# The opening of a hybrid decoder step: x blocks loaded first, w_in without a ring, first units accumulated block by block

**Trace summary.** How to read it: one execution, slowest core, us unless ns; L and a number is a source line. 1 busy time by engine, 2 the same in 40 slices (tenths; PEclk the granted TensorE clock), 3 DMA queues, 4 the chain that set the end, 5 groups by cost and what they waited for, 6 DMA issues and landing times. The chain is left out here.

```text
span 1485.6 us, 23111 instructions
## 1 busy us (share of the span) xinstructions
PE 1341.1 (90%) x8141; PEld 1088.9 (73%) x8141; DVE 717.0 (48%) x1274; ACT 714.4 (48%) x1337; POOL 428.2 (29%) x416
## 2 busy tenths in 40 slices
PE   5699999999994799999999899999964999999987
PEld 1389999999993567777777677777742666666655
DVE  1622332323323776766676566666316245444443
ACT  3534444454232566666666475756753232333322
POOL 1020111101113234343434243434325333333310
PEclk9699999999996999999999999999985899999999
DMA  9541121202114000000000000000036765665620
GB/s 368 205 134 47 51 74 51 66 30 69 31 36 159 5 8 5 16 4 17 5 16 4 14 8 12 8 9 8 11 86 232 211 189 181 170 162 183 186 70 31
DMA packets 86825, 117.75 MB, mean 79 GB/s; under 512 B 17720, under 2 KB 69221, under 8 KB 84544
## 3 DMA queue, kind: packets, MB, share of 16 engines
q1 hardware_dynamic: 67704, 72.65, 17.3%
q0 software_dynamic: 3456, 25.17, 4.6%
q10 hardware_dynamic: 15568, 18.65, 3.7%
HBM read 90.70 MB, written 25.98 MB: 79 GB/s over the span
## 5 line engine op out<-in xcount | busy, mean ns | idle before, releaser
L1101 POOL TENSOR_TENSOR pt_lo<-pt,pt_hi 128x512 fp32r<-128x512 f32 (+2 forms) x160 | 171.3, 1070 | 259.3 <-ACT pt_hi L1005 259.0
L1004 ACT ACTIVATE pt<-att_ps_s 128x512 f32<-128x512 f32 (+1 forms) x320 | 170.3, 532 | 147.3 <-PE att_ps_s L1260 79.1
L1161 DVE TENSOR_REDUCE mx<-att_ps_p 128x1 f32<-128x512 f32 (+2 forms) x300 | 177.4, 607 | 95.7 <-PE att_ps_p L1230 76.1
L108 PE MATMUL front_ps_u<-h_hi,w_hi 128*128 128x256 f32 x768 | 220.3, 287 | 0.0
L109 PE MATMUL front_ps_u<-h_lo,w_hi 128*128 128x256 f32 x768 | 217.0, 283 | 0.0
L110 PE MATMUL front_ps_u<-h_hi,w_lo 128*128 128x256 f32 x768 | 215.5, 281 | 0.0
L1172 DVE TENSOR_TENSOR pt_lo<-pt,pt_hi 128x512 fp32r<-128x512 f32 (+1 forms) x160 | 122.0, 763 | 98.5 <-ACT pt_hi L1005 96.8
L1005 ACT ACTIVATE pt_hi<-att_ps_s 128x512 fp32r<-128x512 f32 (+1 forms) x320 | 169.4, 529 | 0.0
L110 PEld LDWEIGHTS front_ps_u<-h_hi,w_lo 128*128 128x128 f32 x768 | 145.4, 189 | 0.0
L108 PEld LDWEIGHTS front_ps_u<-h_hi,w_hi 128*128 128x128 f32 x768 | 144.5, 188 | 0.5
L109 PEld LDWEIGHTS front_ps_u<-h_lo,w_hi 128*128 128x128 f32 x768 | 144.3, 188 | 0.5
(11 more groups left out here) (325 smaller groups left out, 2603.8 us busy)
## 6 DMA issues: line engine op xcount, KB each, us to landing
x_rows<-in_x_prompt_dram SPq DMA_DIRECT2D x32, 512.0 KB, 4.2
ada<-in_ada_w_dram SPq DMA_DIRECT2D x8, 1024.0 KB, 13.1
out_dram<-y ACTq DMA_DIRECT2D x16, 512.0 KB, 8.6
w_raw<-in_w_in_dram SPq DMA_DIRECT2D x8, 976.0 KB, 8.5
ada_gate<-in_ada_w_dram POOLq DMA_DIRECT2D x8, 512.0 KB, 5.3
pool_scratch<-mixed SPq DMA_DIRECT2D x32, 128.0 KB, 1.9
gate_att_scratch<-gate_a SPq DMA_DIRECT2D x16, 256.0 KB, 2.4
att_scratch<-o_cols SPq DMA_DIRECT2D x32, 128.0 KB
```

Of the source, the lines that this page charges most:

```text
L108: pe.matmul(out, lhs[0], rhs[0], start=first, stop=False)
L1004: act.activation(pt[:, k % 2, 0:n], ps_s[:, k % 2, 0:n], ACT.Exp, scale=SCALE)
L1101: pool.tensor_tensor(ph[1][:, k % 4, 0:n], pt[:, k % 2, 0:n], ph[0][:, k % 4, 0:n].bitcast(F32), ALU.subtract).then_inc(p_lo_ready[1], 1)
L1161: dve.tensor_reduce(mx[:, I % 2, r, c:c + 1], chunk_bank(g, n)[:, 0:width], AX.X, ALU.max).then_inc(chunk_read, 1)
```

**Old kernel.**

| | before |
|---|---|
| median of three runs | 1486.89 us |
| profiled execution, its own time | 1487.35 us |
| span of the trace | 1485.6 us |
| TensorE matmul busy | 1341.1 us (90%) |
| VectorE, ScalarE, GpSimd busy | 717.0, 714.4, 428.2 us |
| mean granted TensorE clock | 0.957 |
| moved by DMA in the first slice of the page, in the second | 368, 205 GB/s |

**Reference program.**

```python
mod = einsum('bd,de->be', silu(c), ada_w) + ada_b
shift, scale, gate = split(mod, 3)
h = rmsnorm(x, norm_w) * (1 + scale) + shift
z = einsum('btd,de->bte', h, w_in)          # w_in is (1024, 1952)
# columns of z: q latent 256 | kv latent 128 | rotary key 32 |
#               attention gate 512 | pool input u 512 | pool gate 512
# then attention on the latents (2048 prompt tokens, 8 samples with a cache),
# a pooling mixer on u, both gated, one output projection, final rmsnorm
```

**Modification.** The two first x blocks are loaded ahead of `ada`; their scaling, transposes and splits run within the modulation. All eight raw blocks have places of their own, in the memory of `w_lo`, so that no load waits for a buffer; `w_lo` of a block overwrites its raw block and so waits for that block's sample product. TensorE takes a block into the first rows and the first two groups (`arrive`) two blocks behind the sample products, and the body of the first 256 tokens leaves these out. The gate loads start at the last raw block; the tables are loaded behind the last raw block.

```diff
+        AHEAD = 2
+        w_hi = m("w_hi", [P, KC, DIN], F32R)
+        low_at = m.at
+        w = [w_hi, m("w_lo", [P, KC, DIN], F32R)]
+        raw = nc.alloc_sbuf_tensor_at("w_raw", [P, KC, DIN], F32, offset=low_at)
...
-        raw = [m(f"w_raw{k}", [P, DIN], F32) for k in range(NR)]
...
         @block.sync
-            def load_w(c):
-                if c >= NR:
-                    sp.wait_ge(w_lo_ready, c - NR + 1)
-                    sp.wait_ge(samples_done, c - NR + 1)
-                sp.dma_start(raw[c % NR][:], w_in[:, c, :]).then_inc(raw_in[c % NR], 16)
...
+            for b in range(2):
+                load_x(b, b)
             for k in range(KC):
                 sp.dma_start(ada[:, k, :], ada_rows[:, k, 0:2 * D]).then_inc(ada_in[k], 16)
...
-            for b in range(2):
-                load_x(b, b)
             for c in range(KC):
-                load_w(c)
-                if c == NR:
+                sp.dma_start(raw[:, c, :], w_in[:, c, :]).then_inc(raw_in[c], 16)
+                if c == KC - 1:
                     sp.dma_start(cosk[:], t["c_rope_rows"][0]).then_inc(tab_in, 16)
...
         @block.scalar
+            for b in range(2):
+                h_high(0, 0, b)
             act.wait_ge(coef_ready, 1)
             for c in range(KC):
                 w_high(c)
-                if c < 2:
-                    h_high(0, 0, c)
...
         @block.gpsimd
-            pool.wait_ge(ada_in[KC - 1], 16)
+            pool.wait_ge(raw_in[KC - 1], 16)
...
         @block.vector
             def w_low(c):
                 dve.wait_ge(w_hi_ready, c + 1)
+                dve.wait_ge(samples_done, c + 1)
...
+            for b in range(2):
+                x_variance(b, b)
+            for b in range(2):
+                x_rstd(b, b)
+            dve.wait_ge(vec_turned, 1)
+            dve.tensor_copy(vec_t[:], ps_z[:, 0:16]).then_inc(vec_ready, 1)
+            for b in range(2):
+                h_low(0, 0, b)
             dve.wait_ge(bias_in, 96)
             dve.wait_ge(mod_summed, 1)
             dve.tensor_tensor(mod[:], ps_mod, bias[:], ALU.add).then_inc(mod_ready, 1)
...
         @block.tensor
+            def arrive(c):
+                pe.wait_ge(w_lo_ready, c + 1)
+                last = mm3(pe, ps_z[:, 0:LA], [part[:, c, 0:P] for part in hb[0]], [part[:, c, 0:LA] for part in w],
+                           c == 0, c == KC - 1)
+                if c == KC - 1:
+                    last.then_inc(z_done, 1)
+                for g in range(2):
+                    for i, off in enumerate((OFF_U, OFF_GP)):
+                        cols = slice(OFF_GA + off + g * P, OFF_GA + off + (g + 1) * P)
+                        out = ps_u[:, g, i * T:(i + 1) * T]
+                        pe.matmul(out, w[0][:, c, cols], hb[0][0][:, c, :], start=(c == 0 and i == 0), stop=False,
+                                  skip_group_check=True)
+                        pe.matmul(out, w[0][:, c, cols], hb[0][1][:, c, :], start=False, stop=False, skip_group_check=True)
+                        last = pe.matmul(out, w[1][:, c, cols], hb[0][0][:, c, :], start=False, stop=(c == KC - 1),
+                                         skip_group_check=True)
+                    if c == KC - 1:
+                        last.then_inc(unit_done, 1)
...
                 def group(g):
-                    columns(s, e, g, (OFF_U + g * P, OFF_GP + g * P))
+                    if not first or g >= 2:
+                        columns(s, e, g, (OFF_U + g * P, OFF_GP + g * P))
...
                 for b in range(2):
-                    rows(s, e, b)
+                    if not first or b == 1:
+                        rows(s, e, b)
...
+                if k == 4 or k == 6:
+                    turn_x(k // 2 - 2, k // 2 - 2)
...
-            turn_x(0, 0)
             pe.wait_ge(hs_step, 2)
             for c in range(KC):
                 samples(c)
-                if c == 1:
-                    turn_x(1, 1)
+                if c == AHEAD - 1:
+                    pe.wait_ge(h_lo, 2)
+                if c >= AHEAD:
+                    arrive(c - AHEAD)
+            for c in range(KC - AHEAD, KC):
+                arrive(c)
```

More of the change, by code:

```diff
@@ L160, in build @@
         COLS = [slice(g * 512, min(DIN, (g + 1) * 512)) for g in range(4)]
-        NR, NGATE, NU = 3, 2, 6
+        AHEAD = 2
+        NGATE, NU = 2, 6
         m = Map(nc, after_keep)
-        w = [m("w_hi", [P, KC, DIN], F32R), m("w_lo", [P, KC, DIN], F32R)]
+        rows_at = m.at
+        lat = m("lat_rows", [P, 2, LA], F32)
+        w_hi = m("w_hi", [P, KC, DIN], F32R)
+        low_at = m.at
+        w = [w_hi, m("w_lo", [P, KC, DIN], F32R)]
+        raw = nc.alloc_sbuf_tensor_at("w_raw", [P, KC, DIN], F32, offset=low_at)
         hb = []
         for e in range(2):
-            raw_at = m.at
+            small_at = m.at
             hb.append([m(f"h_hi{e}", [P, KC, T], F32R), m(f"h_lo{e}", [P, KC, T], F32R)])
@@ L175, in build @@
         xt = m("x_rows", [P, 2, D], F32)
-        rows_at = m.at
-        lat = m("lat_rows", [P, 2, LA], F32)
         cols_at = m.at
@@ L199, in build @@
         zs = Map(nc, rows_at)("zs", [P, 512], F32)
-        m = Map(nc, raw_at)
-        raw = [m(f"w_raw{k}", [P, DIN], F32) for k in range(NR)]
-        assert m.at <= ring_at - 2 * (PREV + T) * 4
         m = Map(nc, ring_at)
@@ L206, in build @@
         ada = m("ada", [P, KC, 2 * D], F32)
+        assert m.at <= low_at
+        m = Map(nc, small_at)
         c_sb = m("c_sb", [NC, D], F32)
@@ L215, in build @@
         rstd_s = m("xs_rstd", [DB, 1], F32)
+        assert m.at <= ring_at
         ps_x = psum("ps_x", [P, 2, 512])
@@ L226, in build @@
         gate_in = [sem(f"gate_in{k}") for k in range(NGATE)]
-        raw_in = [sem(f"raw_in{k}") for k in range(NR)]
+        raw_in = [sem(f"raw_in{c}") for c in range(KC)]
         x_in = [sem("x_in0"), sem("x_in1")]
@@ L366, in w_high @@
             def w_high(c):
-                act.wait_ge(raw_in[c % NR], 16 * (c // NR + 1))
-                act.activation(w[0][:, c, :], raw[c % NR][:], ACT.Copy, scale=coef_a[:, c, DB:NC]).then_inc(w_hi_ready, 1)
+                act.wait_ge(raw_in[c], 16)
+                act.activation(w[0][:, c, :], raw[:, c, :], ACT.Copy, scale=coef_a[:, c, DB:NC]).then_inc(w_hi_ready, 1)
             def squares(s, n, b):
@@ L527, in w_low @@
                 dve.wait_ge(w_hi_ready, c + 1)
-                dve.scalar_tensor_tensor(out=w[1][:, c, :], in0=raw[c % NR][:], scalar=coef_a[:, c, DB:NC],
+                dve.wait_ge(samples_done, c + 1)
+                dve.scalar_tensor_tensor(out=w[1][:, c, :], in0=raw[:, c, :], scalar=coef_a[:, c, DB:NC],
                                          in1=w[0][:, c, :].bitcast(F32), op0=ALU.mult, op1=ALU.subtract).then_inc(w_lo_ready, 1)
@@ L621, in _ @@
             dve.tensor_copy(mask_k[:], masks[:, 1, :])
-            dve.wait_ge(vec_turned, 1)
-            dve.tensor_copy(vec_t[:], ps_z[:, 0:16]).then_inc(vec_ready, 1)
             dve.wait_ge(xs_squared, 1)
@@ L632, in _ @@
             dve.tensor_tensor(mod[:], ps_mod, bias[:], ALU.add).then_inc(mod_ready, 1)
-            for b in range(2):
-                x_variance(b, b)
             dve.wait_ge(mod_turned, 1)
@@ L644, in _ @@
             last.then_inc(coef_ready, 1)
-            for b in range(2):
-                x_rstd(b, b)
             dve.wait_ge(coef_ready, 1)
@@ L661, in _ @@
                 w_low(c)
-                if c < 2:
-                    h_low(0, 0, c)
             for b in range(2):
@@ L685, in samples @@
             def samples(c):
-                pe.wait_ge(raw_in[c % NR], 16 * (c // NR + 1))
+                pe.wait_ge(raw_in[c], 16)
                 for g in range(4):
                     cols = COLS[g]
-                    last = pe.matmul(ps_zs[g * STRIP:(g + 1) * STRIP, 0:cols.stop - cols.start], hs[:, c, :], raw[c % NR][:, cols],
+                    last = pe.matmul(ps_zs[g * STRIP:(g + 1) * STRIP, 0:cols.stop - cols.start], hs[:, c, :], raw[:, c, cols],
                                      start=(c == 0), stop=(c == KC - 1), skip_group_check=True)
@@ L706, in rows @@
                 for c in range(KC):
-                    if isinstance(n, int) and n == 0:
-                        pe.wait_ge(w_lo_ready, c + 1)
                     cols = slice(b * P, (b + 1) * P)
```

**Forecast.** TensorE waits for data in the opening and bounds everything behind: sample products from 37 us, blocks to 65.7, gap and bias to 68, tail of 8.4 to 76.5 against 89.2, some 12.7 us gained: 1474.0 us, range 1469.5 to 1480.0.

**Outcome.** Run time went down by 1.1%.

| | before | changed |
|---|---|---|
| median | 1486.65 us (four runs, 1485.35 to 1489.12) | 1468.64 us (four runs, 1465.68 to 1474.75) |
| ratio to before, 95% interval | | 0.9886, 0.9860 to 0.9911 |
| profiled execution, its own time | 1487.35 us | 1474.75 us |
| span of the trace | 1485.6 us | 1472.9 us |
| start of the first transposes of latent rows | 89.05 us | 71.66 us |

A forecast was written before the change was run, and what follows sets the result against it.

The forecast's parts named there:

- The main cause: Opening: first rows and both groups move between the sample products, 4.65 + 12.0 us at full clock, about 2.1 per block.
- The size: Whole kernel: 1474.0 us, range 1469.5 to 1480.0, from some 12.7 us gained in the opening; faster 0.91.
- one term of the sum: Start of the sample products: near 37 us, as loading x delays the modulation 2.8 us and turning x perhaps 2 more.
- the gap of 1.5 us: End of the block stretch, after 65.7 us: copies of the sample sums and the last low part leave about 1.5 us.
- The pace: Sample products and blocks from 37 us: 45 after two products and a first half-clock block, 65.7 after the rest.
- The wait for the bias: After the last blocks: the bias round trip, 6.9 us from the last sample product, adds about 1 us, reaching 68.
- the tail of gates, rows and gates: End of the opening, from 68 us: gates, second rows and gates add 8.4 us, reaching 76.5 against 89.2.
- The ring: Loads of w_in before the change: a block starts loading only when an older is used up; one product waited 7.38 us.
- The way to slower: Dense stretch: clock stays at half, eight blocks cost 33 us and products 15, kernel about 1493 us; slower 0.04.
- Behind the opening: Rest of the kernel: everything is bound by TensorE, so nearly all of some 12.7 us stays.

**Why the prediction was right in its mechanism and short in its size.**

**The main cause, right.** The forecast was that TensorE's first rows and first two groups, some 17 us of work at full clock, would move into the time in which it waited for w_in. That is what happened: with this accumulation alone added to the kernel before, the first transposes of latent rows started at 76.9 us instead of 89.05, 12.2 of the 17.4 us that the whole change gained there (71.66 us). Of these 12.2, 8.4 are idle time and 3.8 are matmuls that ran shorter. With the other two parts of the change (x first, blocks without a ring) and without the accumulation, the gain was 6.1 us. The timed runs say the same: 0.9926 and 0.9964 of the time before, 0.9886 for the whole change. The 11.3 us that leaving it out cost are not all work put back: the bias came 2.9 us later behind bulk loads, and the first group ran 1.5 us longer at the clock left by that wait.

**The size, too small.** 1474.0 us were forecast, a gain of 12.7 at the first transposes of latent rows; 1468.64 us were measured, 0.9 below the lower end of the range, with 17.4 there. Most of the difference is one term of the sum. The forecast let the sample products start at 37 us, 2.5 later than the 34.5 of before, for two costs of x ahead: a modulation 2.8 us later, and perhaps 2 more for turning x and making its low part. (From 34.5 these costs alone would give 39.3; for the 37 no further reason was given.) They started at 33.4 us. The modulation was indeed later, but by 2.55 us for both costs together (its copy on VectorE at 30.78 instead of 28.23). And before the change TensorE had then waited for scaled x and turned its first block ahead of the first sample product, by the timeline of TensorE before:

```profile
32.61 1.97 PE L682 MATMUL front_ps_x<-ident,x_rows 128*128 128x128 f32 x8 [2.98 <-ACT x_rows L357]
34.51 2.42 PE L690 MATMUL front_ps_u<-w_raw,hs 128*32 128x512 f32 x16
```

Those transposes were now done between the modulation's products, at 1.1 us for eight, and from the transposes of the modulation rows to the first sample product it took 1.9 us instead of 5.5. The term was 3.6 us too large: it named what x ahead costs and not what it takes off the path. A second, smaller term was the gap of 1.5 us for the copies of the sample sums and the last low part. It did not show: TensorE was busy with the last two blocks until 62.3 us, while VectorE had made the last low part by 59.8.

**The pace, right, in part by luck.** Eight accumulations and eight sample products were 28.7 us in the forecast, and took 28.9 (33.4 to 62.3). Behind the first block, seven accumulations of 2.1 us and five products of 1 us were 19.7 and took 20.0 (42.33 to 62.3). Ahead of it the terms were off and cancelled: three products and the first block were 9 us in the forecast and took 9.0, but with 2.1 us of waits for blocks, which had not been counted, and with only one of the products and part of the first block at half clock. The wait for the bias was 0.75 us, forecast 1, and the tail of gates, rows and gates 8.6, forecast 8.4.

**The ring, read too simply.** The forecast blamed the three-buffer ring for the waits of before. The longest of them, 7.4 us, was for a block that was issued at 41.3 us, behind six loads of tables (issued from 38.1 us on), and came only at 50.9. With x loaded behind the modulation weights, the kernel without the ring came to the latent rows no sooner (77.1 us) than the one with it (76.9). In these traces the free loading pays only together with x ahead, and then by what it does for the bias. With the ring's waits put back into the changed kernel the blocks were nearly in time (last sample product at 54.4 us, longest wait for a block 1.5). But the tables, and behind them the next x blocks and the gate loads, came later, and these last were still being moved when the sample sums went out: the sums took 6.0 us to land instead of 1.1, and 6.0 us of the gain were lost. With the tables moved in front of the fifth block the bias was in time, and that block late, so that TensorE waited 3.6 us for it: 8.5 us of the gain were lost, 1.3 of them ahead of the first sample product.

**The clock.** The way to slower, a clock at half level through the dense stretch, did not come: the granted clock was 0.94 from 40 to 50 us and 1.00 from 50 to 60. From the start to the first transposes of latent rows the same 326 matmuls were busy for 51.7 us and not 58.9, so 7.2 of the 17.4 us are time of matmuls, and 10.2 are idle time. The clock is not a cause by itself: with filler transposes in the old waits the first rows ran at full clock, but the bias was not there, the clock fell behind that wait, and the latent rows came no sooner (89.4 us). What the accumulation would gain at half clock was not run.

**Behind the opening, right.** The forecast that nearly all of the gain stays behind the opening holds for the median: 18.0 us (interval 13.2 to 20.8, 0.0089 and 0.0140 of 1486.65) against 17.4 at the first transposes of latent rows. It is no sharper than that: the one profiled execution kept 12.7, and with x behind the modulation weights, 5.4 us later in the opening, the timed runs are not told from the whole change (0.9897 and 0.9886).

**What to carry to other kernels.**

When an engine waits for weights block by block, let it accumulate over the blocks as they come; that alone brought 12 of 17 us here, and loading sooner without it ended in the next wait (the bias, 5.1 us). Count what an early load takes off the path as well as what it delays. And look at what is in the DMA queues when a small transfer on the path goes out: 69 KB took 1.1 us with the queues nearly empty (DMA share 0.09) and 6.0 with x blocks and gate loads still in them (1.01).

**What the runs showed of the hardware that had not been expected.**

Sample products of the same shape took 1.93 us or 1.06 us by the clock granted at the time, and the level was lost again: behind a wait of 2.24 us in the kernel with filler transposes, the granted clock was 0.78 over the next group, which took 7.6 us; in the kernel before, where the clock was at full level (1.00), the same group took 6.1. The dense stretch of the changed kernel, from 37.6 us on, fell to half level once, at its beginning (the third sample product took 1.82 us), and was at the full one from 42.3 to 62.3 us (1.00). In the first 20 us the recorded clock is no guide: it shows 1.00 while the modulation products, of the same shape, take the 1.93 us of half level.
